# Down projection of the middle parts of each FFN as seven-product units, in one ring of weight slots

**Profiler page.** The page is one execution under the profiler, slowest core; times in us unless marked ns, Lnnn a source line. Parts: engine busy times, 40 slices in busy tenths (PEclk is TensorE's granted clock), DMA queues, the critical chain, the costliest instruction groups (busy, mean ns, idle before and its releaser), DMA issues.

```text
span 887.2 us, 17038 instructions
## 1 busy us (share of the span) xinstructions
PE 873.8 (98%) x7087; PEld 859.4 (97%) x7087; DVE 602.8 (68%) x904; ACT 400.3 (45%) x642; POOL 80.5 (9%) x76
## 2 busy tenths in 40 slices
PE   9999999999998999999999999999999999899998
PEld 8999999999998999999888999999999999899998
DVE  7968455886557876755786687885458864578644
ACT  8645213654125543434754466553136542255420
POOL 0010001110001100013423001100011100111000
PEclk9999999999999999999999999999999999999999
DMA  8356515762537732522312607755258535577241
GB/s 303 86 154 168 150 53 147 196 158 84 167 94 204 174 91 84 189 75 73 117 45 62 179 24 214 185 137 157 82 145 210 145 103 147 141 168 189 84 122 61
DMA packets 54221, 119.03 MB, mean 134 GB/s; under 512 B 4960, under 2 KB 6112, under 8 KB 54144
## 3 DMA queue, kind: packets, MB, share of 16 engines
q1 hardware_dynamic: 41808, 95.01, 32.3%
q0 software_dynamic: 10608, 20.45, 14.8%
q10 hardware_dynamic: 1728, 2.48, 0.8%
HBM read 113.98 MB, written 3.60 MB: 133 GB/s over the span
## 4 chain that ended last, share of the span: by engine, by line
PE 88%; DMA 7%; DVE 2%; issue 2%; ACT 1%; SPq 0%; DVEq 0%; ACTq 0%
PE ps L617 42%; PE ps L737 14%; PE ps L739 14%; PE ps L738 13%; DMA full<-gu 6%; PE ps L955 1%; PE ps L973 1%; PE ps L964 1%; PE ps L794 1%; DMA xT<-x 1%; PE ps L928 0%; DVE wlo L1532 0%; DVE sqx L1790 0%; PE ps L878 0%; DVE hlo L1653 0%
## 5 line engine op out<-in xcount | busy, mean ns | idle before, releaser
L737 PE MATMUL ps<-xhi,whi 128*128 128x260 f32 (+1 forms) x1092 | 311.2, 285 | 7.9 <-ACT u2c L1214 7.9
L739 PE MATMUL ps<-xhi,wlo 128*128 128x260 f32 (+1 forms) x1092 | 310.7, 285 | 0.0
L738 PE MATMUL ps<-xlo,whi 128*128 128x260 f32 (+1 forms) x1092 | 310.2, 284 | 0.0
L737 PEld LDWEIGHTS ps<-xhi,whi 128*128 128x128 f32 x1092 | 206.1, 189 | 8.9 <-issue 8.9
L738 PEld LDWEIGHTS ps<-xlo,whi 128*128 128x128 f32 x1092 | 206.2, 189 | 0.0
L739 PEld LDWEIGHTS ps<-xhi,wlo 128*128 128x128 f32 x1092 | 206.2, 189 | 0.0
L1600 DVE TENSOR_TENSOR wlo<-full,whi 128x1024 fp32r<-128x1024 f32 (+1 forms) x117 | 160.3, 1394 | 0.0
L1124 ACT CAST whi<-raw 128x1024 fp32r<-128x1024 f32 (+1 forms) x73 | 73.1, 1002 | 157.2 <-PE ps L617 150.7
L617 PE MATMUL ps<-hhi,whi 128*128 128x268 f32 (+1 forms) x690 | 140.4, 285 | 0.3
L617 PE MATMUL ps<-hlo,whi 128*128 128x268 f32 (+1 forms) x690 | 140.1, 284 | 0.0
L617 PE MATMUL ps<-hhi,wlo 128*128 128x268 f32 (+1 forms) x690 | 139.7, 284 | 0.0
(11 more groups left out here) (202 smaller groups left out, 1074.5 us busy)
## 6 DMA issues: line engine op xcount, KB each, us to landing
full<-gu SPq DMA_DIRECT2D x78, 512.0 KB, 4.6
full<-gu POOLq DMA_DIRECT2D x39, 512.0 KB, 6.1
raw<-d SPq DMA_DIRECT2D x32, 448.0 KB, 3.6
full<-gu SPq DMA_DIRECT2D x39, 256.0 KB, 4.7
raw<-d SPq DMA_DIRECT2D x16, 512.0 KB, 4.5
raw<-w_in SPq DMA_DIRECT2D x10, 512.0 KB, 3.7
raw<-gu SPq DMA_DIRECT2D x8, 512.0 KB, 4.6
raw<-w_out SPq DMA_DIRECT2D x8, 512.0 KB, 4.1
```

What stands on the lines that cost most here:

```text
L737: nc.tensor.matmul(dst, whi_t, xhi_t, start=(first and pr == 0), stop=False, skip_group_check=True)
L738: nc.tensor.matmul(dst, whi_t, xlo_t, start=False, stop=False, skip_group_check=True)
L739: last = nc.tensor.matmul(dst, wlo_t, xhi_t, start=False, stop=(pr == KC - 1), skip_group_check=True)
```

**Timings so far.**

| | before |
|---|---|
| median of 3 runs | 888.79 us |
| the profiled execution, its time | 889.01 us |
| its span in the profile | 887.2 us |
| TensorE (PE) busy, matmuls | 873.8 us, 98%, 7087 |
| VectorE (DVE) busy | 602.8 us, 68% |
| ScalarE (ACT) busy | 400.3 us, 45% |
| chain that ended last, TensorE | 88% |
| chain, DMA into `full` | 6% |
| load of `full` (512 KB), issue to landing, median | 4.6 us |
| accumulating DMA into `full` (512 KB), the same | 6.1 us |

**Reference program.**

```python
def _rmsnorm(x, g):
    xf = x.astype(jnp.float32)
    y = xf * lax.rsqrt(jnp.mean(jnp.square(xf), axis=-1, keepdims=True) + EPS)
    return (y * g.astype(jnp.float32)).astype(x.dtype)

def _half_ffn(x, norm_g, w_gate, w_up, w_down):
    h = _rmsnorm(x, norm_g)
    return x + 0.5 * ((jax.nn.silu(h @ w_gate) * (h @ w_up)) @ w_down)
...
        xp = _half_ffn(xp, ffn1_norm[l], ffn1_w_gate[l], ffn1_w_up[l], ffn1_w_down[l])
        u, q, k, v = _project(_rmsnorm(xp, mix_norm[l]), pos_p, w_in[l], q_norm[l], k_norm[l])
        mixed = jnp.concatenate([_pool_mix(u, pos_p, pool_w[l], pool_scale[l]),
                                 _swa_prompt(q, k, v, attn_sinks[l])], axis=-1)
        xp = xp + mixed @ w_out[l]
        xp = _half_ffn(xp, ffn2_norm[l], ffn2_w_gate[l], ffn2_w_up[l], ffn2_w_down[l])
```

**Change tried.** D_FF is cut in four parts of 4, 6, 6 and 6 tiles. The down projection of the first and the last ("whole") is done as before, two output tiles in one unit of the ring. That of the middle two ("spread") is done in four units of seven products each: one unit makes two output tiles from the six tiles of the part, and each product has 3 pairs of tiles, 7 x 3 x 3 = 63 matmuls. Its weight blocks are 384 columns wide and are summed and split as those of gate and up. The hidden tiles of a spread part are summed in pairs too (`pair_sums`) and all seven blocks of a pair are split (`pair_hi`, `pair_lo`). The factor `rstd` is now applied to each hidden tile (`scale_tile`), not to the results of down, so that those are added to `xT` in one instruction. All units of an FFN, of the three kinds, use the same ring of three slots, in the order of `PLAN`; a part's down units follow the second gate unit of the next part.

```diff
-PARTS = ((4, 7, 7), (7, 7, 7))
-TILES = (8, 7, 7)
-AT = (0, 8, 15)
+FIRST = (0, 4, 10, 16, 22)
+SPREAD = (False, True, True, False)
+AHEAD = 2
 KC = KD // 2
 BLK = KC * P
+PAIRS = 3
...
+def sequence(s):
+    seq = []
+    for f in range(PLAIN[s], KF):
+        seq.append(("gate", f))
+        for p in range(3):
+            if f == FIRST[p + 1] + AHEAD - 1:
+                seq += [("spread" if SPREAD[p] else "whole", p, q) for q in range(4)]
+    return seq + [("whole", 3, q) for q in range(4)]
+PLAN = (sequence(0), sequence(1))
...
+        def load_strassen(s, v):
+            unit, r, w = PLAN[s][v], v % 3, width(s, v)
+            if unit[0] == "gate":
+                src = a[f"gu{s + 1}"][:, unit[1] * 4 * BLK:(unit[1] + 1) * 4 * BLK]
+            else:
+                at = (FIRST[unit[1]] * KD + unit[2] * 4 * PAIRS) * P
+                src = a[f"d{s + 1}"][:, at:at + 4 * DBLK]
+            src = src.rearrange("p (b c) -> p b c", b=4)
+            if strassen(s, v - 3):
+                sp.wait_ge(products, product_no(s, v - 3, "P5"))
+            elif v >= 3:
+                sp.wait_ge(unit_done, whole_unit(s, PLAN[s][v - 3][1], 2 * PLAN[s][v - 3][2] + 1) + 1)
+            sp.dma_start(full[:, r, 1:5:3, 0:w], src[:, 2:3, :].to_broadcast([P, 2, w])).then_inc(c_loaded[r], 16)
+            sp.dma_start(full[:, r, 0:4:3, 0:w], src[:, 0:2, :]).then_inc(a_loaded[r], 16)
+            if strassen(s, v - 3):
+                sp.wait_ge(products, product_no(s, v - 3, "P4"))
+            sp.dma_start(full[:, r, 6, 0:w], src[:, 3, :]).then_inc(b_loaded[r], 16)
+        def load_whole(s, v):
+            _, p, q = PLAN[s][v]
+            t = d_tiles(p)
+            if strassen(s, v - 3):
+                sp.wait_ge(products, product_no(s, v - 3, "P4"))
+            elif v >= 3:
+                sp.wait_ge(unit_done, whole_unit(s, p, 2 * PLAN[s][v - 3][2] + 1) + 1)
+            at = (FIRST[p] * KD + 2 * q * t) * P
+            sp.dma_start(d_of(full, s, v), a[f"d{s + 1}"][:, at:at + 2 * t * P]).then_inc(d_loaded[q], 16)
...
+        def unit_product(s, v, name):
...
+                   pair_bank(s, v, n) if name in ("P7", "P4") else single_bank(n))
             first = name in ("P1", "P7")
+            hi_t, lo_t, pairs = (xhi7, xlo7, KC) if g else (hhi7, hlo7, PAIRS)
+            for pr in range(pairs):
                 cols = slice(pr * P, (pr + 1) * P)
+                whi_t, wlo_t = whi7[:, v % 2, block, cols], wlo7[:, v % 3, block, cols]
+                mhi_t, mlo_t = tokens(hi_t, pr, slot, n), tokens(lo_t, pr, slot, n)
+                nc.tensor.matmul(dst, whi_t, mhi_t, start=(first and pr == 0), stop=False, skip_group_check=True)
...
+        def units(s):
+            for v, unit in enumerate(PLAN[s]):
+                before_it = strassen(s, v - 1)
+                if unit[0] == "whole":
+                    q, t = unit[2], d_tiles(unit[1])
+                    if q == 0:
+                        down(s, v, 0, [0])
+                        p3(s, v - 1)
+                        p4(s, v - 1)
+                        down(s, v, 0, list(range(1, t)))
+                    else:
+                        down(s, v, 2 * q)
+                    if s and unit[1] == 3 and q == 3:
+                        down(s, v, 7, None, (0,))
+                        down(s, v, 7, None, (1,))
+                    else:
+                        down(s, v, 2 * q + 1)
+                    continue
+                p1(s, v)
+                p7(s, v)
+                if before_it:
+                    p3(s, v - 1)
+                p6(s, v)
+                if before_it:
+                    p4(s, v - 1)
+                p2(s, v)
+                p5(s, v)
         plain_products_1()
+        units(0)
...
+                    if q == 0:
+                        silu_1(s, v - 1)
+                        if unit[1] == 3:
+                            tile_hi(s, KF - 1)
+                    if q < 3:
+                        d_split_hi(s, v + 1)
+                    elif more:
+                        hi_a(s, v + 1)
+                        hi_b(s, v + 1)
...
+        def pair_hi(s, f):
+            n, k = STAGES[s]["n"], (f - FIRST[part_of(f)]) // 2
+            act.wait_ge(hsums_made, 3 * (pair_no(s, f) + 1))
+            nc.scalar.copy(hhi7[:, k, 0:7 * n], hfull7[:, k, 0:7 * n]).then_inc(hpair_hi, 1)
...
+        def add_odd(s, v):
+            u, c0, n, (_, p, q) = unit_no(s, v), STAGES[s]["c0"], STAGES[s]["n"], PLAN[s][v]
             cols = slice(c0, c0 + 2 * n)
+            dve.wait_ge(up1_taken, u + 1)
+            dve.wait_ge(up0_taken, u + 1)
+            x_d = xT[:, 2 * q + 1, cols]
+            nc.vector.scalar_tensor_tensor(out=x_d, in0=upn[:, cols], scalar=0.5, in1=x_d, op0=ALU.mult, op1=ALU.add
...
+            n, c0, p = STAGES[s]["n"], STAGES[s]["c0"], part_of(f)
...
+                    dve.wait_ge(unit_done, whole_unit(s, p - 1, KD - 1) + 1)
+            dve.wait_ge(hid_made, (KF - PLAIN[0]) * s + f - PLAIN[s] + 1)
+            if SPREAD[p]:
+                dst = hfull7[:, t // 2, (t % 2) * 2 * n:(t % 2 + 1) * 2 * n]
+            else:
+                dst = hfull[:, t, cols]
+            nc.vector.tensor_tensor(dst, hid2[:, f % 2, cols], rstd[:, cols], ALU.mult).then_inc(hscaled, 1)
+        def pair_sums(s, f):
+            n, k, e = STAGES[s]["n"], (f - FIRST[part_of(f)]) // 2, 3 * pair_no(s, f)
+            t = hfull7[:, k, 0:7 * n].rearrange("p (b n) -> p b n", n=n)
+            dve.wait_ge(hscaled, KF * s + f + 1)
+            nc.vector.tensor_tensor(t[:, 4:6, :], t[:, 0:4:3, :], t[:, 1:2, :].to_broadcast([P, 2, n]), ALU.subtract
+                                    ).then_inc(hsums_made, 1)
+            dve.wait_ge(hsums_made, e + 1)
+            nc.vector.scalar_tensor_tensor(out=t[:, 6, :], in0=t[:, 3, :], scalar=-1.0, in1=t[:, 4, :], op0=ALU.mult,
+                                           op1=ALU.subtract).then_inc(hsums_made, 1)
+            dve.wait_ge(hsums_made, e + 2)
+            nc.vector.scalar_tensor_tensor(out=t[:, 1, :], in0=t[:, 2, :], scalar=-1.0, in1=t[:, 6, :], op0=ALU.mult,
+                                           op1=ALU.subtract).then_inc(hsums_made, 1)
+        def pair_lo(s, f):
+            n, k = STAGES[s]["n"], (f - FIRST[part_of(f)]) // 2
+            dve.wait_ge(hpair_hi, pair_no(s, f) + 1)
+            for left, right in ((0, 4 * n), (4 * n, 7 * n)):
+                nc.vector.tensor_tensor(hlo7[:, k, left:right], hfull7[:, k, left:right],
+                                        hhi7[:, k, left:right].bitcast(F32), ALU.subtract).then_inc(hpair_lo, 1)
...
-            if s and p == 2:
+            dve.wait_ge(unit_done, whole_unit(s, p, d) + 1)
+            if s + p:
+                dve.wait_ge(x_added, x_updates(s, p))
+            if s and p == 3:
                 if d >= 2:
...
+                if u_before:
+                    take_up0(s, v - 1)
+                    if PLAN[s][v - 1][0] == "gate":
+                        make_hid(s, v - 1)
+                    else:
+                        add_odd(s, v - 1)
+                take_single(s, v)
+                if f is None:
+                    continue
+                if f in (FIRST[1] + 2, FIRST[2] + 2, FIRST[3] + 2):
+                    scale_tile(s, f - 2)
+                    scale_tile(s, f - 1)
+                elif v and f - 1 not in (FIRST[1], FIRST[2], FIRST[3]):
+                    scale_tile(s, f - 1)
+                if f in (FIRST[1] + 2, FIRST[1] + 4, FIRST[1] + 6, FIRST[2] + 2, FIRST[2] + 4, FIRST[2] + 6):
+                    pair_sums(s, f - 1)
+                if f == FIRST[3] + 2:
+                    tile_lo(s, f - 2)
+                    tile_lo(s, f - 1)
+                elif (v and f - 1 < FIRST[1]) or f - 1 > FIRST[3] + 1:
+                    tile_lo(s, f - 1)
```

More of the change, by code:

```diff
@@ L117 @@
 ORDER = (0, 2, 4, 6, 1, 3, 5, 7)
[L120 to L142, removed]
@@ new lines, in strassen, with part_of, unit_no, numbers @@
+def strassen(s, v):
+    return 0 <= v < len(PLAN[s]) and PLAN[s][v][0] != "whole"
+def part_of(f):
+    return max(p for p in range(4) if FIRST[p] <= f)
+def unit_no(s, v):
+    return sum(strassen(t, w) for t in range(s + 1) for w in range(len(PLAN[t]) if t < s else v))
+def numbers():
+    out, n = {}, 0
+    for s in range(2):
+        for v, unit in enumerate(PLAN[s]):
+            if unit[0] == "whole":
+                names = [("P3", v - 1), ("P4", v - 1)] if strassen(s, v - 1) else []
+            elif strassen(s, v - 1):
+                names = [("P1", v), ("P7", v), ("P3", v - 1), ("P6", v), ("P4", v - 1), ("P2", v), ("P5", v)]
+            else:
+                names = [("P1", v), ("P7", v), ("P6", v), ("P2", v), ("P5", v)]
+            for name, w in names:
+                n += 1
+                out[s, w, name] = n
+    return out
@@ new lines, with product_no, slot_uses, whole_unit @@
+NUMBER = numbers()
+ALL_PRODUCTS = (max(NUMBER[k] for k in NUMBER if k[0] == 0), len(NUMBER))
```

(222 more changed lines are left out.)

696 lines of the change are left out of this document (299 added, 397 removed).

**Effect.** Change in run time: +1.1%.

The changed kernel takes 899.18 us (median of four executions; 898.21 us is the lowest) against 889.11 us before (median of four). The ratio is 1.011, with a 95% interval of 1.009 to 1.014: slower by about 1%.

What follows compares the result with a forecast made beforehand. TensorE was taken to bound the kernel where the change acts, if VectorE keeps up. 888.8 - 17.5 (matmuls) - 7.9 (old part starts) + 5 (late loads) + 6 (full VectorE) = 874.4 us; predicted 875 us, range 867 to 887.

Steps and rivals of the forecast that it cites:

- 6 us of waits for a full VectorE: In some 24 gate units of spread parts, VectorE has 10.4 to 11 us, level with TensorE; waits add 6 us.
- 5 us behind the first whole part: First gate unit behind four short whole units has its slot only 12 us early; 2 to 3 us per FFN, 5 in all.
- Matmuls taken away are time taken away: In down, 72 fewer matmuls in each FFN save TensorE 17.5 us in sum, as long as VectorE keeps up.
- the way named as strongest to a slower kernel: VectorE falls back a microsecond in each of 24 loaded units, 24 us, ending about 892 us; slower by over 0.5%: 0.07.
- The 7.9 us of waits at the old part starts: TensorE's waits for ScalarE's copy behind a late load of the emptied ring, 7.9 us, go with one ring.

**Why the prediction was wrong.**

It forecast 875 us (867 to 887) and the kernel took 899.18 us, slower than before instead of faster.

**The main cause.** The change takes 144 matmuls away, worth 17.5 us, and gives back more where gate units (gate and up products) and whole down units (those done as before, two output tiles each) follow each other, nearly all of it at two such switches in each FFN. In the changed kernel TensorE is idle for 30.4 us (13.4 us before), and its granted clock falls to 0.50 behind the waits, a mean of 0.988 against 0.996. The larger part of this comes from the order of VectorE's instructions, above all at the last whole part: with two pairs of them exchanged and nothing else, the kernel took 880.58 us, 18.6 us less (some 2 us of it ahead of the first whole part). Most of the rest comes from the loads behind the first, short whole part: with parts of 6, 6, 6 and 4 tiles in place of 4, 6, 6 and 6 alone it took 889.54 us, 9.6 us less. With both it took 874.77 us, 24.4 us less, which is 1.6% faster than before. That this is the forecast's own number is chance: its 6 us of waits for a full VectorE and its 5 us behind the first whole part are not what that kernel waits for.

**Matmuls taken away are time taken away: right.** The count fell by 144 as forecast. With the exchange and the new part sizes, which bring idle time and clock back to about those of before, the kernel came to 874.77 us, 14.3 us under the 889.11 us of before; the estimate was 17.5 us. It had a bit more idle time (14.8 against 13.4 us) and a bit less clock loss (0.002 x 872.5 = 1.7 us against 3.5 us), so some 3 us of the 17.5 us aren't found again. Gaps shorter than the overlap of two matmul records would not show as idle time; that this is where they are was not shown.

**6 us of waits because VectorE is full in the paired gate units: wrong, too high.** These are the 24 gate units in which VectorE also sums and splits pairs of hidden tiles; the forecast gave it 10.4 to 11 us of work in a unit of 10.4 us. VectorE is busy for some 19 us of 20 there, 10.0 us in a unit: the costs of its instructions were as forecast, but their records overlap, so that their sum overstates its time. TensorE shows 20.00 us of 20 in most of these stretches, and its idle time in all 24 units comes to about 1.5 us. So the way named as strongest to a slower kernel, a microsecond lost in each of these units, was not the one that happened, though its 892 us had the right sign.

**5 us of waits behind the first whole part: right mechanism, less than half of what it cost.** The loads of three gate units are asked for 5.9 us apart there, since a whole unit of four tiles is that short. The forecast took 10.7 us for load and accumulating DMA, their usual times (6.1 us of it for the second); in this crowd the accumulating one alone took up to 8.9 us. The waits were 9.1 us in the two FFNs (5.2 us for the copy `u2c`, 3.9 us for the last result added to `xT`, which stands behind the sums of the late weights), and behind them lie two of the six stretches at half clock, 2 x 1.7 = 3.4 us: 12.5 us together. With the accumulating DMAs of these units cut to 16 columns, the waits there were gone and the kernel took 885.41 us (one execution), 12.2 us less than an execution of the changed kernel with 897.58 us, close to the 12.5 us counted. How much of this is crowding and how much the length of a load with an accumulating DMA behind it stays open.

**The step that failed: nothing was put down for the last whole part.** The forecast read the new order of units for when the ring's slots come free, and not for what stands ahead of what on VectorE. The last whole part follows its own gate units directly, so its first output tile needs the up half and the hidden tiles of the last two units. In the changed order these stand behind the low parts of whole weights, for which VectorE, in the first FFN, waits 4.1 us and again 2.1 us on ScalarE. TensorE waits for 12.8 us there in the two FFNs (7.1 us for the low part of the last tile, 3.6 us for `u4c`, 2.1 us for `upn`), and four stretches at half clock follow, 4 x 1.7 = 6.8 us. With the two pairs exchanged TensorE's idle time at these switches was 4.0 us, where it was 12.7 us, and no stretch was below full clock there. That VectorE cannot run the ready instruction first is seen in the trace, which has it idle with that instruction behind. The Trainium skill says the same: "The DVE's queue is one in-order queue" (DVE: scalar operands, raw-bit mode, write accounting and state across instructions, section Flops that outlive an instruction).

**The clock was left out of the sum.** By the mean granted clock of the two profiled executions, the loss is 0.012 x 895.8 = 10.7 us, against 0.004 x 887.2 = 3.5 us before: 7.2 us more. (The mean clock varies: 0.985 to 0.988 in the executions of the changed kernel, 0.992 to 0.998 in 14 of the kernel before.) Idle time adds 17.0 us. -17.5 + 17.0 + 7.2 is 6.7 us, where the spans differ by 8.6 us, from 887.2 to 895.8 us; the remaining 2 us are not explained (the clock is given to three places, which is good for 0.4 us either way).

**The 7.9 us of waits at the old part starts: right that they would go**, as there are no such starts now, but what came was of the same kind, a copy of ScalarE behind a late load.

**What to carry to other kernels.**

When a schedule is made anew, walk each in-order engine through every switch between kinds of unit and ask of every instruction that can wait what stands behind it: an instruction with nothing urgent in it (the low part of weights that TensorE uses only in the next whole unit) must not stand ahead of one that TensorE needs next. Work taken off the busiest engine also makes the units shorter that cover the loads; here the loads behind the four shortest units of the ring, asked for 5.9 us apart, were the ones that came late. Waits of TensorE should be priced with what follows them: here each of the six falls of the clock cost about 1.7 us more.

**What the runs showed of the hardware.**

In the changed kernel the granted clock fell behind some of TensorE's waits and not behind others. The waits of 1.8 us at 102 us and of 2.2 us at 618 us were followed by full clock (1.00 from 104 to 110 and from 620 to 626 us). Those of 2.8 us at 110 us, of 2.4 us at 626 us and of 3.6 us at 346 us were followed by a stretch at 0.50. So was a wait of 1.8 us at 336 us, which came behind one of 1.0 us with only six matmuls between them. With VectorE's two pairs of instructions exchanged, the last switch of the first FFN had waits of 2.0 us in all, spread over 12 us, and the clock stayed at 1.00. A fall needs no recorded wait either: in the kernel before, the clock was 0.83 from 430 to 440 us with TensorE busy for 10.00 us of 10, among matmuls of 1 and 2 columns.

In stretches of 2 us no value below 0.50 was seen, and the values between lie at the edges of a stretch. The trace has 10 or 11 matmuls in 2 us at 0.50, and 18 to 20 at 1.00. The Trainium skill (TensorE: Matmul & The Clock Gate, section What's actually happening) names two states of TensorE's clock, 1.2 and 2.4 GHz; this trace agrees, with these two levels and no third.

VectorE could be nearly full without costing TensorE time: from 120 to 320 us of the changed kernel it was busy for 181 of 200 us, in the fullest 20 us of that (220 to 240 us) for 19.34 us, and TensorE idled for 0.1 us in the whole stretch.
